# Hybrid S5 and pooling layer on eight cores: another order of the front, from the input projection to the prompt half's scan

## What was changed

The orders of TensorE, ScalarE and the banks are changed together. The transposes of the second token group follow those of the first with no `wz(1)` between; two `ua` come in a row twice; `w0(1)`, `w0(2)` and `w0(3)` come earlier among them, `wz(3)` comes later, and more of `z` follows the last `ua`. The loads of sample rows 8 to 13 are issued ahead of all stores of `u`, after the transposes that free their slots, and VectorE takes the statistics of rows 8 to 10 ahead of its first evictions of Z. GpSimd issues all 64 gathers of `W0R` after its last block of G instead of 24 of them between blocks 13 and 14. The coefficients of B-bar are written to PSUM, and of the two intermediate products one goes to PSUM.

```diff
@@ -208,33 +208,30 @@
     use("ada1", 0, 0, 1)
     pair("wz", 0)
     pair("w0", 0)
-    use("A", 0, 0, 8)
+    use("A", 0, 0, 16)
+    ua(0, 0, 2)
     pair("wz", 1)
-    use("A", 0, 8, 16)
-    ua(0, 0, 2)
+    ua(0, 2, 3)
     pair("wz", 2)
-    ua(0, 2, 3)
+    pair("w0", 1)
+    ua(0, 3, 5)
     pair("wz", 3)
-    ua(0, 3, 4)
     z(0)
-    pair("w0", 1)
-    ua(0, 4, 5)
+    pair("w0", 2)
+    ua(0, 5, 6)
     pair("wz", 4)
     z(1)
-    ua(0, 5, 6)
+    ua(0, 6, 7)
     pair("wz", 5)
     z(2)
-    ua(0, 6, 7)
+    ua(0, 7, 8)
+    pair("w0", 3)
+    z(3)
     pair("wz", 6)
-    z(3)
-    ua(0, 7, 8)
-    pair("w0", 2)
+    z(4)
     pair("wz", 7)
-    z(4)
-    z(5)
-    pair("w0", 3)
-    z(6)
-    z(7)
+    for gb in range(5, 8):
+        z(gb)
     banks, turn = (0, 1, 2, 3, 4, 5), 0
     use("A", 1, 0, 8)
     pair("w0", 4)
@@ -403,6 +400,7 @@
     ps = [psum[:, 512 * i:512 * i + 512] for i in range(8)]
     pZ = [ps[4 + i].rearrange("p (g i) -> p g i", g=64) for i in range(2)]
     X2 = psum[:, 3072:4096].rearrange("p (g i h) -> p g i h", g=8, i=8)
+    CRp, CIp = [ps[3][:, 64 * i:64 * i + 64] for i in range(2)]
     AAp, BBp = [ps[6][:, 128 * i:128 * i + 128].rearrange("p (r g) -> p r g", r=2) for i in range(2)]
     T2P = ps[7].rearrange("p (r q g) -> p r q g", r=2, q=4)
     def sem(name):
@@ -552,18 +550,19 @@
         ld(dcol[:], dr.dcol, small_in)
         for q in range(4, 8):
             load_x(q)
+        e.wait_ge(*full_at("A", 0, 7))
+        for q in range(8, 12):
+            load_x(q)
+        e.wait_ge(*full_at("A", 0, 15))
+        for q in range(12, 14):
+            load_x(q)
         store_u(0, 0)
         store_u(0, 1)
         load_uz(0)
         for ct in range(2, 8):
             store_u(0, ct)
             load_uz(ct - 1)
-            if ct == 5:
-                for q in range(8, 12):
-                    load_x(q)
         load_uz(7)
-        for q in range(12, 14):
-            load_x(q)
         ld(bub[:], dr.bub.partition_broadcast(128), lam_bub_st_in)
         e.wait_ge(*full_at("A", 1, 7))
         for q in range(14, 16):
@@ -770,11 +769,8 @@
                 e.dma_start(out=wpool[:].rearrange("p a b -> p (a b)"), in_=dr.w_pool[0]).then_inc(identb_band_in, 16)
             if sub == 11:
                 load_to(9)
-            if sub == 13:
-                e.wait_ge(*free_at("A", 1, 15))
-                for blk in range(3):
-                    gather(blk)
-        for blk in range(3, 8):
+        e.wait_ge(*free_at("A", 1, 15))
+        for blk in range(8):
             gather(blk)
         load_to(tile_no[0, "glu", 1] + 1)
         for gb in range(4):
@@ -1005,33 +1001,32 @@
         wz(0)
         w0(0)
         transposes("A", 0, 0, xs[0], (ln_done["A"], 4))
-        wz(1)
         transposes("A", 0, 1, xs[0], (ln_pool, 4))
         ua(0, 0)
         ua(0, 1)
+        wz(1)
+        ua(0, 2)
         wz(2)
-        ua(0, 2)
+        w0(1)
+        ua(0, 3)
+        ua(0, 4)
         wz(3)
-        ua(0, 3)
         z(0, 0)
-        w0(1)
-        ua(0, 4)
+        w0(2)
+        ua(0, 5)
         wz(4)
         z(0, 1)
-        ua(0, 5)
+        ua(0, 6)
         wz(5)
         z(0, 2)
-        ua(0, 6)
+        ua(0, 7)
+        w0(3)
+        z(0, 3)
         wz(6)
-        z(0, 3)
-        ua(0, 7)
-        w0(2)
+        z(0, 4)
         wz(7)
-        z(0, 4)
-        z(0, 5)
-        w0(3)
-        z(0, 6)
-        z(0, 7)
+        for gb in range(5, 8):
+            z(0, gb)
         e.wait_ge(wz_made, 16)
         transposes("A", 1, 0, xs[1], (ln_done["A"], 8))
         w0(4)
@@ -1319,40 +1314,39 @@
         kern(0)
         e.wait_ge(mod_made, 1)
         modulated("A", 0, 0, hT[0], sc1p, sh1)
-        wz(1)
         modulated("A", 0, 1, hT[0], sc1p, sh1)
         e.wait_ge(small_in, 48)
         ua(0, 0)
+        ua(0, 1)
+        wz(1)
         wy(2)
-        ua(0, 1)
+        ua(0, 2)
         wz(2)
         wy(3)
-        ua(0, 2)
+        kern(1)
+        ua(0, 3)
+        ua(0, 4)
         wz(3)
-        ua(0, 3)
         z0(0)
-        kern(1)
-        ua(0, 4)
         wy(4)
+        kern(2)
+        ua(0, 5)
         wz(4)
         z0(1)
-        ua(0, 5)
         wy(5)
+        ua(0, 6)
         wz(5)
         z0(2)
-        ua(0, 6)
+        ua(0, 7)
+        wy(6)
+        kern(3)
+        z0(3)
         wz(6)
-        z0(3)
-        ua(0, 7)
-        kern(2)
-        wy(6)
+        z0(4)
         wz(7)
-        z0(4)
         wy(7)
-        z0(5)
-        kern(3)
-        z0(6)
-        z0(7)
+        for gb in range(5, 8):
+            z0(gb)
         for q in range(8, 14):
             sd("A", 1, q % 8)
         for q in range(8, 12):
@@ -1618,19 +1612,20 @@
         tt(t1, T["nr"], lre, ALU.mult)
         tt(t2, PWi[:, 1, :], lim, ALU.mult)
         tt(T["cr"], t1, t2, ALU.add)
-        tt(T["cr"], T["cr"], T["m2"], ALU.mult)
+        tt(CRp, T["cr"], T["m2"], ALU.mult)
         tt(t1, PWi[:, 1, :], lre, ALU.mult)
         tt(t2, T["nr"], lim, ALU.mult)
         tt(T["ci"], t1, t2, ALU.subtract)
-        tt(T["ci"], T["ci"], T["m2"], ALU.mult)
+        tt(CIp, T["ci"], T["m2"], ALU.mult)
         for ri in range(2):
             cp(AA[:, ri, :], PWr[:, 8, :])
         ts(BB[:, 0, :], PWi[:, 8, :], -1.0, ALU.mult)
         cp(BB[:, 1, :], PWi[:, 8, :])
         ln_a(0, 4)
-        crb = T["cr"].unsqueeze(2).broadcast_to([128, 64, 16])
-        cib = T["ci"].unsqueeze(2).broadcast_to([128, 64, 16])
-        tb1, tb2 = [w[:].rearrange("p a g i h -> p (a g i h)").bitcast(F32).rearrange("p (g h) -> p g h", h=16) for w in WZ]
+        crb = CRp.unsqueeze(2).broadcast_to([128, 64, 16])
+        cib = CIp.unsqueeze(2).broadcast_to([128, 64, 16])
+        tb1 = WZ[0][:].rearrange("p a g i h -> p (a g i h)").bitcast(F32).rearrange("p (g h) -> p g h", h=16)
+        tb2 = X2.rearrange("p g i h -> p (g i) h")
         e.wait_ge(bmat_in, 16)
         tt(tb1, Bm[:, 0], crb, ALU.mult)
         tt(tb2, Bm[:, 1], cib, ALU.mult)
@@ -1683,10 +1678,11 @@
         ln_a(4, 8)
         for blk in range(1, 8):
             wz_products(blk)
+        for q in range(8, 11):
+            ln_stats(q)
         z_out(0, 17)
         z_out(0, 19)
-        for q in range(8, 12):
-            ln_stats(q)
+        ln_stats(11)
         z_out(0, 21)
         z_out(0, 23)
         for q in range(12, 14):
```

## The program it belongs to

```python
h = layer_norm(x) * (1.0 + mod[:, 1]) + mod[:, 0]
z = h @ lp['w_in'] + lp['b_in']           # u_a (1024), u_b (512), g_a, g_b
# s5_direction(u_a, ...), forward and reverse, 64 groups of 16 channels, 64 states each:
lam_bar = jnp.exp(lam * dt)
b_bar = ((lam_bar - 1.0) / lam)[:, :, None] * b_mat      # complex
bu = jnp.einsum('blgh,gph->blgp', uf, b_bar)
_, s = lax.associative_scan(_combine, (a, bu), reverse=reverse, axis=1)
y = jnp.einsum('blgp,ghp->blgh', s, c_mat).real + d * uf
# then
v = jax.nn.gelu(y_f + y_b)
v = v * jax.nn.sigmoid(v @ lp['w_glu'] + lp['b_glu'])
ya = v @ lp['w_proj_a']
yb = pool_mix(u_b, ...) @ lp['w_proj_b']
merged = jax.nn.sigmoid(g_a) * ya + jax.nn.sigmoid(g_b) * yb
x = layer_norm(DEEPNORM_ALPHA * x + mod[:, 2] * (merged @ w_out + b_out), ln1_g, ln1_b)
h2 = layer_norm(x) * (1.0 + mod[:, 4]) + mod[:, 3]
f = jnp.square(jax.nn.relu(h2 @ w_mlp1 + b_mlp1)) @ w_mlp2 + b_mlp2
x = layer_norm(DEEPNORM_ALPHA * x + mod[:, 5] * f, ln2_g, ln2_b)
```

## Where the time went without the edit

| | before |
|---|---|
| median of 3 executions | 1305.42 us (1300.67 to 1419.29) |
| profiled execution's own time | 1310.38 us |
| span of its slowest core (core 6) | 1309.3 us |
| spans of the cores | 1289.6 to 1309.3 us |
| busy: PE, DVE, ACT, POOL | 1042.6, 752.9, 504.0, 298.0 us |
| 77 to 164 us (prompt projections and Z): PE, DVE, ACT, POOL busy, of 87 us | 63.74, 53.33, 48.79, 44.15 us |
| granted clock, DMA share there | 0.81, 0.58 |
| 164 to 276 us (prompt scan): PE, DVE busy, of 112 us | 53.99, 95.12 us |
| 276 to 324 us (Y): PE busy, DMA share | 46.28 us, 0.99 |
| 324 to 360 us: PE busy, DMA share | 5.94 us, 1.02 |

### One profiled run, no edit

The page is one execution under the profiler, slowest core; times in us unless marked ns, Lnnn a source line. Parts: engine busy times, 40 slices in busy tenths (PEclk is TensorE's granted clock), DMA queues, the critical chain, the costliest instruction groups (busy, mean ns, idle before and its releaser), DMA issues.

```text
span 1309.3 us, 20637 instructions; the slowest of 8 cores (1289.6 to 1309.3 us)
## 1 busy us (share of the span) xinstructions
PE 1042.6 (80%) x6666; PEld 526.0 (40%) x6666; DVE 752.9 (58%) x1452; ACT 504.0 (38%) x717; POOL 298.0 (23%) x308
## 2 busy tenths in 40 slices
PE   0287627559199999578999988969999699999894
PEld 0253424236154444154443544424444344444341
DVE  7896488832066888977775110547337842451266
ACT  4275468533063321258885101125214484320000
POOL 2464558901001230000002300001053200041000
PEclk9987767769599999788999988979999899999897
DMA  8845759699957877774745386499946518541515
GB/s 207 176 114 144 198 109 210 112 228 243 251 84 146 147 130 182 161 151 92 157 86 145 85 173 159 95 234 224 170 117 123 120 49 192 94 133 34 96 34 96
DMA packets 90730, 186.53 MB, mean 142 GB/s; under 512 B 48320, under 2 KB 54272, under 8 KB 82176
## 3 DMA queue, kind: packets, MB, share of 16 engines
q0 software_dynamic: 15936, 78.42, 36.4%
q1 hardware_dynamic: 58528, 93.20, 25.9%
q10 hardware_dynamic: 16160, 13.57, 3.3%
HBM read 219.29 MB, written 40.08 MB: 198 GB/s over the span
## 4 chain that ended last, share of the span: by engine, by line
PE 40%; DVE 23%; DMA 12%; issue 9%; SPq 7%; ACT 4%; POOL 2%; DVEq 1%; ACTq 1%; POOLq 0%
PE psum L862 14%; PE psum L1158 12%; SPq L501 7%; PE psum L1147 4%; DVE T1S L1766 3%; DMA s5wP<-u 3%; DMA yout<-xf 3%; DVE T1S L1763 2%; PE psum L1074 2%; DVE RS L1770 2%; DMA Cm<-cmat 2%; DVE T2S L1764 2%; DMA s5wS<-u 2%; PE psum L954 1%; PE psum L1090 1%
## 5 line engine op out<-in xcount | busy, mean ns | idle before, releaser
L862 PE MATMUL psum<-h2T,wring 128*128 128x512 bf16 x1024 | 229.0, 388 | 8.3 <-ACT h2T L1196 8.3
L1158 PE MATMUL psum<-wring,hid 128*128 128x512 bf16 x768 | 174.0, 389 | 5.7 <-ACT hid L1416 3.2
L862 PEld LDWEIGHTS psum<-h2T,wring 128*128 128x128 bf16 x1024 | 101.7, 100 | 134.6 <-issue 26.0
L1899 DVE TENSOR_TENSOR rl<-psum,gate 128x512 f32<-128x512 f32 x32 | 22.1, 692 | 185.0 <-PE psum L1158 159.2
L1158 PEld LDWEIGHTS psum<-wring,hid 128*128 128x128 bf16 x768 | 76.0, 100 | 100.8 <-issue 15.8
L1429 ACT ACTIVATE rl<-psum,bias 128x512 f32<-128x512 f32 x128 | 87.2, 683 | 73.6 <-PE psum L862 68.1
L712 POOL DMA_DIRECT2D wring<-w x32 | 17.2, 537 | 359.7 <-PE psum L862 235.0
L862 PE MATMUL psum<-hTP,wring 128*128 128x512 bf16 x384 | 92.1, 395 | 2.5 <-ACT ZS L1178 1.7
L1887 DVE TENSOR_TENSOR hid<-rl 128x512 bf16<-128x512 f32 x48 | 41.8, 883 | 58.5 <-ACT rl L1429 58.5
L1074 PE MATMUL psum<-vT,wring 128*128 128x512 bf16 x256 | 57.5, 388 | 12.1 <-DMA vT<-v 12.1
L1766 DVE TENSOR_TENSOR T1S<-T1S,T2S 128x128 f32<-128x128 f32 x128 | 54.3, 424 | 13.4
(11 more groups left out here) (228 smaller groups left out, 1978.9 us busy)
## 6 DMA issues: line engine op xcount, KB each, us to landing
wring<-w POOLq DMA_DIRECT2D x32, 1024.0 KB, 10.1
wring<-w_ada POOLq DMA_DIRECT2D x12, 1024.0 KB, 16.2
xsl<-xin SPq DMA_DIRECT2D x16, 512.0 KB, 9.6
xj<-xin SPq DMA_DIRECT2D x128, 64.0 KB, 2.4
x1s<-xj SPq DMA_DIRECT2D x16, 512.0 KB, 5.5
xf<-x1s SPq DMA_DIRECT2D x16, 512.0 KB, 8.7
yout<-xf SPq DMA_DIRECT2D x128, 64.0 KB, 9.3
wy<-WYb ACTq DMA_DIRECT2D x16, 256.0 KB, 3.3
```

What stands on the lines that cost most here:

```text
L862: t = e.matmul(b[:], lhsT=wv[:, k, cols], rhs=rhs[:, k, ts], start=(k == 0), stop=(k == nk - 1))
L1158: t = e.matmul(b[:], lhsT=hid[:, 8 * ks + k, tb * 128:(tb + 1) * 128], rhs=wv[:, k, :], start=(ks == 0 and k == 0), stop=(ks == 3 and k == 7))
```

## Measured

New time over old: 0.9895, so faster.

The kernel after takes 1291.17 us (median of 10 executions) against 1305.22 us (median of 10) before; the ratio is 0.9895, with a 95% interval of 0.9878 to 0.9911. It is faster by about 14 us, and the prediction was 1290.5 us. Some executions of these kernels are some per cent longer, with the cores of a die at a lower granted clock, and the ratios and the means over executions leave these out.

A forecast was written before the change was run, and what follows sets the result against it. The prompt scan on VectorE was taken to set the end; B-bar, the wz(1) break and Z's loop start it some 14 us earlier: 1305.4 less 14 to 15 is 1290.5 us, 1281 to 1301 in 8 of 10 cases.

The forecast's parts named there:

- B-bar: Ahead of the scan: six VectorE products taking 34.9 to 46.6 us fall to 8 us with PSUM operands, saving 3.7 us.
- prompt scan: VectorE's stretch from 167.4 to 272.5 us, followed by Y: its 105 us stay untouched, starting and ending some 14 us earlier.
- The break between the transposes: TensorE ahead of the first projection: wz(1) there cost about 3.6 us; the projection starts near 74 instead of 81.0 us.
- The loop of Z: Last Z waits for w0(3), that for GpSimd's blocks, these for w0(1) and w0(2); earlier w0 removes about 8 us more.
- Z's end: Z's last eviction, at 163.4 us before the change, was put near 149 us.
- The later `wz(3)`: In the Z stretch: moving wz(3) later gives VectorE one wait of about 3 us, mostly hidden.
- The sample rows ahead of u's stores: Strongest way to slower: 3 MB of rows and 64 gathers delay Uz and W0R; Z and Y 5 us later, 1310 us.
- The gathers behind the last block: GpSimd after its last block: 35 us of issue from about 210 us, done near 245, ahead of Y.
- The gain was to be carried to the end unchanged: Behind the scan: the transfer-bound stretch from 276 to 360 us, released by Y, and the rest shift with it.

## Looking back

### Why the prediction was right in its time, and where its steps missed

The prediction held that VectorE's prompt scan (some 105 us without a break) sets the end of the front, so that the change is worth what it moves the scan's start: about 14 us for 1290.5 us in all. Measured were 1291.17 us, and the scan starts 13.8 us earlier as a mean of the cores (164.1 to 150.3 us). That is the main cause of the 14 us. The sum was met although several of its terms were not.

- B-bar was to save 3.7 us by PSUM operands. It does: 11.5 to 7.8 us with the change whole, and with B-bar alone changed the first projection moved by the same 3.7 us. The reason is in the rows too. In the kernel before VectorE's product of two SBUF operands took 2.10 us while GpSimd worked on SBUF; with one operand in PSUM it takes 1.22 us beside the same work of GpSimd, and GpSimd's own operation, of before and of after on core 6, went from 2.06 to 1.27 us:

```profile
37.19 2.06 POOL L735 TENSOR_TENSOR G<-PX,PX 128x512 f32<-128x512 f32 x1
```

```profile
35.54 1.27 POOL L734 TENSOR_TENSOR G<-PX,PX 128x512 f32<-128x512 f32 x1
```

  It is the overlap that costs, and not two SBUF operands as such: the first of the six products had both in SBUF and took 1.21 us, while GpSimd's operation that began 0.02 us after it took 2.10 us, where the same operation takes 1.06 us after.

  The Trainium skill, page "SBUF — State Buffer", section "Who interferes with whom", says that a VectorE instruction with two SBUF inputs contends with a GpSimd instruction that reads SBUF, and one with at most one SBUF input does not (outside the modes that use two ports). This trace agrees, with 2.10 against 1.22 us.

- The break between the transposes was priced at 3.6 us. On core 6 the stretch from where the first group of transposes resumes to the first projection shrank from 15.7 us (65.25 to 80.96) to 9.65 us (60.83 to 70.48), 6.1 us. TensorE's timeline, of before and of after:

```profile
65.25 5.21 PE L856 MATMUL psum<-ident,xsl 128*128 128x128 f32 x24 [4.77 <-ACT Kb L1178]
73.80 1.86 PE L879 MATMUL psum<-identb,WZ 128*128 128x128 bf16 x16 [3.35 <-DVE WZ L1517]
75.46 5.45 PE L856 MATMUL psum<-ident,xsl 128*128 128x128 f32 x32
80.96 1.89 PE L862 MATMUL psum<-hTP,wring 128*128 128x512 bf16 x8
```

```profile
60.83 9.61 PE L852 MATMUL psum<-ident,xsl 128*128 128x128 f32 x56 [4.77 <-ACT Kb L1173]
70.48 1.89 PE L858 MATMUL psum<-hTP,wring 128*128 128x512 bf16 x8
```

  The mis-sized term: only TensorE's wait was counted (3.35 us in the row), while the transposes of `wz(1)` (1.86 us) stood in the same stretch. The last microsecond is the 56 transposes themselves, 10.7 us in two pieces and 9.6 in one; why is not shown.

- The loop of Z was priced at about 8 us: Z waits for a kernel product, that for GpSimd's blocks, and these for earlier products. From the first projection to Z's end it gave 10.3 us (77.8 to 67.5 us). GpSimd's waits in it fell from 39.5 to 2.9 us, so the loop was read rightly and sized too small. Z's end was forecast near 149 us and came at 140.5. The later `wz(3)` was to add a wait of about 3 us on VectorE. It added none: on core 6 VectorE waited for the transposes of `wz` twice in either kernel, 7.6 us before and 5.8 us after.

- What was not seen is the next wait behind Z. The scan's state tile lies in the place of Z's weight buffers, and their last store must have landed. Before, it had, long ahead of Z's end; after, VectorE waits for it, on average from 140.5 to 147.0 us. GpSimd's earlier slots had moved four loads of 1.75 MB right ahead of that store. That store took 12.3 to 15.0 us to land on the eight cores, against 3.8 to 5.3 us before. With these loads issued one block later the store landed in at most 5.8 us on the core read, no core waited, and the scan started at 142.1 us. This wait, 6.4 us on average, hid the two terms that were too small, which is why the total came out right: by luck. The Trainium skill, page "DMA: Bandwidth & Descriptors", section "Issuing engines are not separate DMA queues", says that transfers issued by ScalarE, SyncE and GpSimd run on the same 16 DMA engines and interleave; the trace agrees, since loads issued by GpSimd stretched ScalarE's store to 14.5 us.

- The sample rows ahead of u's stores were named only as a danger (that they hold up u and so Z). They were a condition of the gain. The scan's start, mean of 8 cores, with B-bar changed in all four cases:

| | rows and gathers as before | rows and gathers as after |
|---|---|---|
| order as before | 161.5 us | 157.8 us |
| order as after | 159.2 us | 150.3 us |

  The order alone gives 2.3 us, rows and gathers alone 3.7 us, both together 11.2 us (17.7 us at Z's end, of which the wait for the store hides a part). Each cell is one profiled execution, and those of two kernels that differ only in the gathers' place are 2.3 us apart (150.3 and 148.0), so the small numbers say little and the 11.2 stands out. Once TensorE is early, VectorE waited 13.8 us (on the core read; 10 to 15 us on all eight) for a late sample row that stands among its evictions of Z. Part of that lateness probably comes from the four loads again: they were issued ahead of the row's load, which then took 17.0 us to land, as a mean of the cores, against 7.2 us in the kernel before. That part was not tried alone. With only the gathers put back the scan started at 148.0 us and the ratio was 0.9887, so it is the rows and not the gathers. The prediction named neither this nor that the order would be worth so little without the rows.

- The scan was called untouched. From its first step to the last keeping of states it fell from 106.4 to 103.4 us. On core 6, 2.3 us of this lie in six small scalings between the first two steps, which took 170.21 to 174.77 us before and 152.42 to 154.64 us after. Single ones, of before and of after:

```profile
172.51 1.23 DVE L1552 SCALAR_TENSOR_TENSOR lnsA<-lnsA 128x1 f32<-128x1 f32 x1
```

```profile
152.68 0.16 DVE L1546 SCALAR_TENSOR_TENSOR lnsA<-lnsA 128x1 f32<-128x1 f32 x1
```

  GpSimd worked on a block of G during them before (166.6 to 173.7 us) and had none at that time after. That this overlap made them long was read from the two traces and not tried alone.

- The gathers behind the last block were to be done near 245 us, ahead of Y. Their issue ran from 211.3 to 246.0 us on core 6, ahead of Y's start, as forecast, and their place made no difference.

- The gain was to be carried to the end unchanged. After the scan and Y it stood at 16.9 us and at the end at 13.7 us, in the two profiled executions. The 3.2 us were lost in the stretch behind, where the change does nothing, and they cancel the 3.0 us by which the scan itself shortened, which is luck once more; the mean granted clock of the cores was 0.905 in the one and 0.902 in the other. With the four loads one block later, too, the earlier scan reached the slowest core's time in one comparison (0.9802 against 0.9895, at a mean clock of 0.918 against 0.909, on two chips) and not in the other (0.9885 against 0.9887, on one chip, with the lowest clock of a core at 0.902 against 0.909). Which part of this is the clock and which the kernel stays open.

### What to carry to other kernels

When several engines wait for each other in turn, price the whole stretch and then ask what each engine does between its freed operations: here a late row load held VectorE and undid 9 us of a better order until it was moved too. When an engine gets ahead of its old time, look at all loads that its next operations need: each of them may now be the late one. Look past the wait that a change removes for the next condition of the same start, above all the landing of stores from a buffer whose place is reused, and for what an engine that is early will now issue ahead of them. A total that comes out right can hide two terms that were too small and one that was missed, so check the milestones as well as the time.

### What the runs showed of the hardware that was not expected

A store of 512 KB that landed in a median of 4.4 us took 14.5 us when 1.75 MB of loads had been issued 1 to 3 us ahead of it by another engine (12.3 to 15.0 us over the eight cores), and at most 5.8 us, on the core read, when they came after it. A load of 512 KB issued by a third engine behind the same loads took 17.0 us instead of 7.2 us, as a mean of the cores, though nothing was changed to isolate it. Elementwise operations on VectorE and GpSimd that overlap on SBUF slowed each other, 1.22 to 2.10 us and 1.27 to 2.06 us, and one VectorE operand moved to PSUM ended it for both.
